# Placing the blocks for counts above 64 in front of the expert loop in a mixture-of-experts layer

**Profile.** One profiled execution on the slowest core, in us unless ns is written; L12 is line 12 of the kernel. 1 busy time (PEld: TensorE's weight loads), 2 busy tenths in 40 slices (PEclk: granted clock), 3 DMA queues, 4 the chain that ended last, 5 costly groups with the idle time before them and its releaser, 6 DMA issues.

```text
span 1549.9 us, 17561 instructions
## 1 busy us (share of the span) xinstructions
PE 1386.2 (89%) x7448; PEld 715.1 (46%) x7448; DVE 402.3 (26%) x856; ACT 274.7 (18%) x483; POOL 118.4 (8%) x31
## 2 busy tenths in 40 slices
PE   5977998999988999989899979998988998999895
PEld 5967997785433333333334323334433334333321
DVE  4599687442401101011011101020111011101103
ACT  4444334510200110011101100010011001001101
POOL 2064563100000000000000000000000000000000
PEclk9989997999899999999999999998999999999998
DMA  8554231456579999999998598994849996799980
GB/s 278 108 145 126 71 110 55 131 199 254 191 296 404 408 407 406 414 384 394 391 406 330 219 384 352 400 412 192 326 177 382 394 418 262 283 415 409 413 330 27
DMA packets 112651, 453.50 MB, mean 293 GB/s; under 512 B 14376, under 2 KB 42280, under 8 KB 79176
## 3 DMA queue, kind: packets, MB, share of 16 engines
q1 hardware_dynamic: 112488, 451.16, 75.2%
HBM read 448.52 MB, written 2.62 MB: 291 GB/s over the span
## 4 chain that ended last, share of the span: by engine, by line
PE 79%; DVE 7%; issue 6%; ACT 3%; DMA 3%; POOL 2%; DVEq 0%; ACTq 0%; POOLq 0%
PE bank L1494 31%; PE bank L1506 16%; PE bank L1487 7%; PE bank L1471 4%; PE bank L1410 3%; DMA raw_w<-w_in_dram 2%; PE bank L1216 2%; PE bank L1217 2%; PE bank L1218 2%; PE bank L1182 2%; PE bank L1418 2%; POOL w_lo L331 2%; DVE arena L1145 2%; PE bank L1311 1%; PE bank L1545 1%
## 5 line engine op out<-in xcount | busy, mean ns | idle before, releaser
L1494 PE MATMUL bank<-w1s,arena 128*64 128x512 f32 (+1 forms) x2560 | 494.0, 566 | 5.2 <-issue 5.2
L1494 PEld LDWEIGHTS bank<-w1s,arena 128*64 128x64 f32 (+1 forms) x2560 | 176.3, 138 | 334.2 <-issue 325.3
L1145 DVE TENSOR_SCALAR arena<-bank 128x256 f32<-128x256 f32 x64 | 24.2, 420 | 859.0 <-PE bank L1494 859.0
L1487 PE MATMUL bank<-arena,consts 128*64 128x512 f32 (+1 forms) x320 | 105.3, 829 | 71.0 <-issue 68.4
L1216 PE MATMUL bank<-hT_hi,w_hi 128*128 128x256 f32 x416 | 125.3, 301 | 11.3 <-POOL w_lo L331 5.4
L764 ACT ACTIVATE arena<-arena 128x256 f32<-128x256 f32 x64 | 23.9, 416 | 624.3 <-DVE arena L1145 624.3
L1506 PE MATMUL bank<-gh,arena 128*64 128x512 f32 (+1 forms) x704 | 127.6, 559 | 1.7 <-ACT arena L752 1.7
L1217 PE MATMUL bank<-hT_lo,w_hi 128*128 128x256 f32 x416 | 121.7, 293 | 0.0
L1218 PE MATMUL bank<-hT_hi,w_lo 128*128 128x256 f32 x416 | 121.4, 292 | 0.0
L1506 PE MATMUL bank<-w2s,arena 128*64 128x512 f32 (+1 forms) x576 | 117.3, 572 | 0.5 <-ACT arena L752 0.5
L331 POOL TENSOR_TENSOR w_lo<-raw_w,w_hi 128x2048 fp32r<-128x2048 f32 x21 | 103.9, 4956 | 161.5 <-ACT w_hi L493 161.5
(11 more groups left out here) (245 smaller groups left out, 1065.6 us busy)
## 6 DMA issues: line engine op xcount, KB each, us to landing
w1s<-w_dram SPq DMA_DIRECT2D x128, 2048.0 KB, 12.8
w2s<-w_dram SPq DMA_DIRECT2D x32, 2048.0 KB, 12.4
gh<-w_dram SPq DMA_DIRECT2D x32, 2048.0 KB, 12.4
raw_w<-w_in_dram SPq DMA_DIRECT2D x24, 1024.0 KB, 5.0
w1s<-wo_dram SPq DMA_DIRECT2D x2, 2048.0 KB, 14.8
lngb<-lnp_dram SPq DMA_DIRECT2D x3, 1024.0 KB, 5.8
raw_w<-w_in_dram SPq DMA_DIRECT2D x8, 256.0 KB, 4.1
w1s<-wb_dram SPq DMA_DIRECT2D x1, 2048.0 KB, 7.9
```

What stands on the lines that cost most here:

```text
L1145: V.tensor_scalar(gm[:, 256 * k:256 * k + 256], ka[:, 256 * k:256 * k + 256], 7.0, None, ALU.min).then_inc(sm["g_clamped"], 1)
L1487: mm(o, lhsT=consts[:, C_PICK + e:C_PICK + e + 1].broadcast_to([P, width]), rhs=b1s[:, c:c + cols], start=True, stop=False, skip_group_che ...
L1494: ins = mm(o, lhsT=tokens(2 * j + k), rhs=w1s[:, s, 2048 * k + c:2048 * k + c + cols], start=False, stop=j == W1C - 1 and k == 1, skip_gro ...
```

**Old kernel.**

- median of 3 runs: 1554.6 us (1547.2 to 1557.79)
- profiled execution, its own time: 1551.7 us
- its span in the trace: 1549.9 us
- mean granted TensorE clock: 0.938
- PE busy: 1386.2 us (89%)
- DVE / ACT / POOL busy: 402.3 / 274.7 / 118.4 us
- read from HBM: 448.52 MB, 291 GB/s over the span
- first layer of the experts, L1494: 494.0 us in 2560 matmuls
- first expert's bias matmul (L1487): starts at 425.01 us
- last expert's bias matmul (L1487): starts at 1503.07 us

**Task.**

```python
SEQ, D_MODEL, N_EXPERTS, TOP_K, D_EXPERT = 256, 1024, 32, 4, 1024
logits = xt @ w_router + b_router                  # [256, 32]
top_val, top_idx = lax.top_k(logits, TOP_K)
comb = einsum("nk,nke->ne", softmax(top_val), one_hot(top_idx, 32))
for e in range(N_EXPERTS):
    hidden = xt @ w1[e] + b1[e]                    # w1[e]: 1024 x 2048 float32
    gate = minimum(hidden[:, :1024], 7.0)
    lin = clip(hidden[:, 1024:], -7.0, 7.0)
    act = gate * sigmoid(1.702 * gate) * (lin + 1.0)
    out = out + comb[:, e:e+1] * (act @ w2[e] + b2[e])   # w2[e]: 1024 x 1024 float32
```

**Modification.** TensorE, VectorE and ScalarE each had, ahead of every expert, a nested `If` whose body stands in line. Now the bodies are basic blocks of their own, one for each expert, placed in front of the loop; each ends with a branch back to its expert. In the loop there is one conditional branch on the count: to the expert's wide block when it is above 64, and otherwise on to the expert's block, which stands right behind it. Each engine jumps once over all its wide blocks to the head of the loop. The count is read again inside the wide block. The work of `overflow` and `expert` is the same.

```diff
@@ -331,6 +331,10 @@
             eng.tensor_tensor(w_lo[:, n % SPLIT, :, :], raw_w[:, n % RAW, :].rearrange("p (k c) -> p k c", k=DC),
                               w_hi[:, n % SPLIT, :, :], ALU.subtract).then_inc(lo_ready[n % SPLIT], 1)
 
+        def count_of(eng, e):
+            return eng.value_load(tab_i[0:1, e:e + 1], min_val=0, max_val=S)
+
+        entry = nc.cur_bb
         block = ctx.enter_context(nc.Block())
 
 
@@ -776,17 +780,22 @@
 
             tokens_in(0, 0)
             tokens_in(0, 1)
+            act.br("act_experts")
             for e in range(NE):
-                cnt = act.value_load(tab_i[0:1, e:e + 1], min_val=0, max_val=S)
-                with act.If(cnt > 64):
+                nc.switch_bb(f"act_wide{e}", parent=entry)
+                cnt = count_of(act, e)
+                overflow(32)
+                with act.If(cnt > 96):
                     overflow(32)
-                    with act.If(cnt > 96):
-                        overflow(32)
-                        with act.If(cnt > 128):
-                            overflow(64)
-                            overflow(64)
-                        act.nop()
+                    with act.If(cnt > 128):
+                        overflow(64)
+                        overflow(64)
                     act.nop()
+                act.br(f"act_expert{e}")
+            nc.switch_bb("act_experts", parent=entry)
+            for e in range(NE):
+                act.br_cond(count_of(act, e) > 64, on_true=f"act_wide{e}", on_false=f"act_expert{e}")
+                nc.switch_bb(f"act_expert{e}", parent=entry)
                 expert(e)
             for t in range(ST):
                 layer_norm(2, t)
...
@@ -1152,17 +1161,22 @@
                     V.scalar_tensor_tensor(act_tok[:, c], ln_[:, c], 1.0, gm[:, c], ALU.add, ALU.mult).then_inc(sm["act_ready"], 1)
 
             choose(0)
+            dve.br("dve_experts")
             for e in range(NE):
-                cnt = dve.value_load(tab_i[0:1, e:e + 1], min_val=0, max_val=S)
-                with dve.If(cnt > 64):
-                    overflow(e, 32, 64)
-                    with dve.If(cnt > 96):
-                        overflow(e, 32, 96)
-                        with dve.If(cnt > 128):
-                            overflow(e, 64, 128)
-                            overflow(e, 64, 192)
-                        dve.nop()
+                nc.switch_bb(f"dve_wide{e}", parent=entry)
+                cnt = count_of(dve, e)
+                overflow(e, 32, 64)
+                with dve.If(cnt > 96):
+                    overflow(e, 32, 96)
+                    with dve.If(cnt > 128):
+                        overflow(e, 64, 128)
+                        overflow(e, 64, 192)
                     dve.nop()
+                dve.br(f"dve_expert{e}")
+            nc.switch_bb("dve_experts", parent=entry)
+            for e in range(NE):
+                dve.br_cond(count_of(dve, e) > 64, on_true=f"dve_wide{e}", on_false=f"dve_expert{e}")
+                nc.switch_bb(f"dve_expert{e}", parent=entry)
                 expert(e)
             for t in range(ST):
                 dve.wait_ge(sm["all_scattered"], t + 1)
...
@@ -1575,17 +1589,22 @@
 
             gather(0, 0)
             gather(0, 1)
+            pe.br("pe_experts")
             for e in range(NE):
-                cnt = pe.value_load(tab_i[0:1, e:e + 1], min_val=0, max_val=S)
-                with pe.If(cnt > 64):
+                nc.switch_bb(f"pe_wide{e}", parent=entry)
+                cnt = count_of(pe, e)
+                overflow(e, 32)
+                with pe.If(cnt > 96):
                     overflow(e, 32)
-                    with pe.If(cnt > 96):
-                        overflow(e, 32)
-                        with pe.If(cnt > 128):
-                            overflow(e, 64)
-                            overflow(e, 64)
-                        pe.nop()
+                    with pe.If(cnt > 128):
+                        overflow(e, 64)
+                        overflow(e, 64)
                     pe.nop()
+                pe.br(f"pe_expert{e}")
+            nc.switch_bb("pe_experts", parent=entry)
+            for e in range(NE):
+                pe.br_cond(count_of(pe, e) > 64, on_true=f"pe_wide{e}", on_false=f"pe_expert{e}")
+                nc.switch_bb(f"pe_expert{e}", parent=entry)
                 expert(e)
             for t in range(ST):
                 scatter(NE // 2 - 1, t, last=True)
```

**After the run.** Run time went down by 2.8%.

The changed kernel takes 1508.34 us (median of 4 runs, 1502.9 to 1511.84), the kernel before 1553.49 us (median of 4, 1547.2 to 1557.79): ratio 0.9723, 95% interval 0.9693 to 0.9752. That is 45 us less.

The account below looks back on a forecast made before the run. It took weight DMA and TensorE as almost level in the expert loop, with weights limiting narrow stretches. Gains of 8, 28 and 12 us summed to about 48, taken as 43, giving 1511 us, range 1496 to 1535.

Parts of the forecast that it names:

- Reading the count is cheap and the taken branch is dear: Ahead of each expert on TensorE: reading the count costs nothing where the test falls through, the taken branch costs 2.35 us.
- 66 us of TensorE's time freed in narrow experts: Expert loop: removing the taken branch, 2.35 us idle each, from 28 narrow experts frees 66 us of TensorE.
- Jumps of the wide experts, 19 us: Four wide experts: each gets a jump out and one back at 2.35 us each, costing TensorE 19 us.
- The weights can't come faster, so narrow stretches give perhaps 8 us: Narrow stretches: DMA is fully busy at 409 GB/s, so only perhaps 8 us shows, where the share was below one.
- 28 us less DMA idle time around wide experts: Around wide experts: TensorE arrives early and overflow overlaps tile arrival, saving 9 us at three of four, 28 us.
- the forecast's split: Division of the expected gain: 28 us at wide experts, 8 in narrow stretches, 12 at the end.
- 12 us at the end, behind the last weights: End of the experts: TensorE follows the last tile closely, needing some 15 us, not 27, which saves 12 us.
- 48 us, 43 after a deduction: Whole kernel: the gains sum to about 48 us, taken as 43 for imperfect catching up and the jumps back.
- The forecast's way to a slower kernel, 10 us for each distant jump: Distant code: jumps cost about 10 us per engine, eight in sequence, 80 less 66, about 1570 us; slower by over 1%: 0.03.

**Why the prediction was right on the time, and where its steps were wrong.**

The main cause of the 45 us: ahead of each of 28 narrow experts (those with at most 64 tokens) TensorE's branch over the overflow code was taken. It cost 2.3 us idle, and about 1.5 us more on average because matmuls behind it ran at a lower clock, which with some later idle time made TensorE's pace 31.3 us per narrow expert, slower than the 30.2 us that an expert's 12.58 MB of weights need at 417 GB/s. With TensorE's code alone moved the kernel took 1511.5 us, the whole gain; with VectorE's and ScalarE's alone moved 1569.9 us, none of it.

- **Reading the count is cheap and the taken branch is dear: right.** It was read from the four wide experts of the kernel before, where the test fell through: the overflow's first matmul stood right at the end of the second layer (825.76 + 7.09 = 832.85). After the change the gap is gone at every narrow expert but the first, which stands behind the jump to the head of the loop (2.59 us). The page "Runtime: NRT & Kernel Launch" of the Trainium skill, section "Instruction fetch mechanics", says that fetching runs ahead in sequence only, in blocks of 16 KiB, and that a taken branch out of the blocks held waits for a fetch. The trace agrees. It holds 123 instruction transfers of 2.02 MB in all before (16.4 KB each) and 70 after. They are TensorE's: with TensorE's code alone moved there were 70 too, with the other engines' alone moved 123. In the kernel before, by the trace's records of the queue, one of them started at each of the 28 taken branches, and the next matmul stood 2.4 to 2.6 us behind its start. At the second expert it started 1.84 us before the second layer ended, and the gap was only 0.66 us. So the idle time at the branch is the wait for an instruction transfer. A transfer that comes in sequence costs nothing: one started at 902.94 in the changed kernel, and TensorE ran on.

```profile
q8 instruction: 123, 2.02, 0.5%
```

```profile
q8 instruction: 70, 1.15, 0.3%
```

| where | transfer starts, takes | next matmul |
|---|---|---|
| before, taken branch, fourth expert | 517.42, 1.06 us | 519.96, 2.54 us behind the start |
| before, taken branch, second expert | 453.69, 1.09 us | 456.19, 2.50 us behind |
| before, later in a narrow expert | 927.08, 1.05 us | 929.49, 2.41 us behind |
| after, entry of the first wide expert | 809.84, 1.10 us | 813.18, 3.34 us behind |

- **66 us of TensorE's time freed in narrow experts: too small.** The price of a taken branch was put at its idle time alone. That part was sized right, the 28 gaps add up to 64 us. After the idle time TensorE's clock was often at the lower level: in the kernel before the granted clock was 0.52 in the bias matmuls (the first of a narrow expert's first layer) that started at 1472.57 and they took 3.58 us; it was 1.00 in those at 1411.68 and they took 1.94 us.

```profile
1472.60:1476.00 3.40, 3.40 (x10) 0.95 (x12) 0.00 (x0) 0.00 (x0) 0.00 (x0) 0.52 0.96 384
1411.70:1413.60 1.90, 1.90 (x10) 0.75 (x12) 0.00 (x0) 0.00 (x0) 0.00 (x0) 1.00 0.97 388
```

  And in five narrow experts TensorE stood idle once more, in straight code of the first layer, for 9.7 us in all, each time with an instruction transfer started 2.4 to 2.6 us before the next matmul. The three longest of these gaps:

```profile
461.04 13.89 PE L1494 MATMUL bank<-w1s,arena 128*64 128x512 f32 x62 [2.06 <-issue]
680.48 15.64 PE L1494 MATMUL bank<-w1s,arena 128*64 128x512 f32 x62 [1.97 <-issue]
929.49 2.82 PE L1487 MATMUL bank<-arena,consts 128*64 128x512 f32 x5 [4.58 <-issue]
```

  The changed kernel has none of them in a narrow expert. Full speed without the branch is 27.0 us per expert. On top come 2.3 us at the branch, 0.5 us of other idle time (the five gaps, and two waits of 2 us for VectorE that both kernels have) and, as the remainder, 1.5 us at the lower clock: 31.3 us, the mean of before. A narrow expert without a further gap took 29.4 to 30.0 us where its matmuls ran at full clock and mostly 31.0 to 31.5 us otherwise. The freed time is 28 x 4.3 = 119 us, of which 75 us show up and the rest is spent waiting for weights.

- **Jumps of the wide experts, 19 us: too small, it was 32.** A wide expert takes about 8 us more. The way out costs 3.0 to 3.4 us of idle time, and behind it the overflow's gather ran at half clock, 7.03 us instead of 3.76 (granted clock 0.50 against 1.00). The second wide expert had a further gap of 4.37 us in that gather, again with an instruction transfer started 2.5 us before its end. The way back costs TensorE nothing visible: the expert's first matmuls at 845.07 follow the scatter (840.73 + 4.41 = 845.14) at once. That the jump back runs beside these 4.4 us of scatter matmuls is argued, not shown.

```profile
813.20:820.30 7.10, 7.01 (x32) 6.87 (x32) 0.00 (x0) 0.00 (x0) 0.00 (x0) 0.50 1.01 415
```

- **"The weights can't come faster, so narrow stretches give perhaps 8 us": wrong, they give about 31.** The forecast took a DMA share of 1.0 and 409 GB/s for the full flow and one interval of 30.5 us for the usual one. The full flow is 1.02 and 417 GB/s. Over the four narrow stretches of before (811 us) the mean was 401 GB/s; the same bytes at 417 take 780 us, 31 us less.
- **28 us less DMA idle time around wide experts: wrong, it was about none.** From the shares of four stretches of 56 to 60 us, DMA idled about 101 us around the wide experts before and 104 us after. TensorE did arrive early, but the jump and the slow gather used up what the early arrival gave, and the third wide expert followed the second so closely that it idled longer than before. Without any wide expert the change still gave 33 us, which the forecast's split would have put at 20.
- **12 us at the end, behind the last weights: right.** It shrank from 27.4 to 15.4 us.

That TensorE's taken branch is what the change wins was right; that the sum came out right (48 us, 43 after a deduction, measured 45) was luck, as sizes erred against each other: the weights' side is 31 + 0 + 12 = 43 us and not 8 + 28 + 12, and TensorE's side is 75 - 32 and not 66 - 19. That TensorE's time counts only down to the weights' pace was tested: with 1.7 us of matmuls added to each narrow expert of the changed kernel (48 us in all) the time rose by 9 us (1517.7), with 3.4 us added by 58 us (1566.0). The forecast's way to a slower kernel, 10 us for each distant jump, did not come true on TensorE, whose jump out cost 3.0 to 3.4 us idle. VectorE stood idle for 6.4 to 10.8 us ahead of the first operation of three of its wide blocks, but its work there had slack: with TensorE's code alone moved that idle time is gone and the kernel is no faster.

**What to carry to other kernels.**

Put the rare branch's code out of line on the engine that sets the pace, so that the common case falls through; price a taken branch with the slow clock behind its idle time, and the out-of-line case with the jump at each engine that the others wait for. Before calling a stretch bound by transfers, look whether anything on the chain of waits waits for them: shares of 0.97 to 1.01 at 390 to 410 GB/s were TensorE's pace, and 1.02 at 417 GB/s was the limit. An engine a little slower than the transfers and one a little faster look alike in shares, and once the transfers set the pace, more speed of the engine wins nothing.

**What the runs showed of the hardware that was not expected.**

- A taken branch cost TensorE 2.2 to 2.5 us of idle time at 26 of 28 narrow experts, mostly beside weights that flowed at 390 to 417 GB/s, and at all 28 an instruction transfer of 16.4 KB had started 2.4 to 2.6 us before the next matmul. The transfer itself took about 1.0 to 1.1 us; what fills the rest isn't known. The far jump to an out-of-line block cost 3.0 to 3.4 us. VectorE stood idle longer ahead of its blocks, 6.4, 7.5 and 10.8 us at three of the four, where it had been 0.3 us in line. Why isn't known.

```profile
DVE arena L1126 <- issue: 26.1, 4, 10.8
```

- An idle time of 2.3 us was followed by half clock in some experts and not in others (bias matmuls of 3.58 and 1.94 us in the rows above), so the pace varied from expert to expert, mostly between 29.4 and 31.5 us, and was 36 to 37 us in two experts with a further gap. With the gap gone the granted clock was 1.00 over whole stretches (1150 to 1240) and 0.99 where TensorE waited 1.3 us and more for weights again and again (550 to 800). There the one wait of 2.38 us was followed by slow matmuls too: 8.79 us for 32 at a granted clock of 0.81 (699.10 to 708.00), against 7.04 us at 1.00 ahead of it. So the lower clock followed an idle time without a branch as well.

```profile
689.69 7.04 PE L1508 MATMUL bank<-w1s,arena 128*64 128x512 f32 x32
699.11 8.79 PE L1508 MATMUL bank<-w1s,arena 128*64 128x512 f32 x32 [2.38 <-DMA w1s<-w_dram]
```
